# Sample rows of the last output tile spread over four partition quarters, and the last full tile's norm step split by columns

## The edit

1. The sample tile's four column blocks go to four quarters of the partitions of one bank: block cg to partitions 32cg to 32cg + 31 of `pE[0]`. TensorE's loop has the weight row kk outside and cg inside. The tile lives in `xq`, 128 partitions by 512 columns, loaded in eight pieces.
2. A LayerNorm row now lies on four partitions. Vector takes mean and variance for each partition, turns the variance into the mean square, and TensorE adds the four quarters of each row with a 128x128 fp32 matrix `qmask` of 0.25 and 0, into two columns of `pE[1]`. Vector copies these back, forms the negative variance, and goes on with the two norm steps over 512 columns, with gain and bias in the same layout (`lnGq`, `lnBq`, from the new input `plq`).
3. For tile 7 the second norm step is split: Vector does columns 1024 to 2047, ScalarE and GpSimd columns 0 to 1023. The two halves are stored apart.
4. SP loads what the samples need after the loads of its second round (`load_samples`, 11 transfers), and the old load of the sample tile goes. The samples are stored in one transfer; the host puts the quarters back in order.

The core of the diff:

```diff
+        def load_samples():
+            sp.dma_start(out=lnGq[:], in_=plqd[:, 0:512]).then_inc(lnq_ld, 16)
+            sp.dma_start(out=lnBq[:], in_=plqd[:, 512:1024]).then_inc(lnbq_ld, 16)
+            sp.dma_start(out=qmask[:], in_=plqd[:, 1024:1152]).then_inc(lnbq_ld, 16)
+            for cg in range(4):
+                for b in range(2):
+                    sp.dma_start(out=xq[32 * cg + 16 * b:32 * cg + 16 * b + 16, :],
+                                 in_=x1s[1088 + 32 * b:1104 + 32 * b, 512 * cg:512 * cg + 512]).then_inc(xq_ld, 16)
...
+            if n == 7:
+                sp.wait_ge(ne_dve, 1)
+                sp.dma_start(out=y_p[r0:r0 + 1017:8, 1024:2048], in_=x32e[n % 3][:, 1024:2048]).then_inc(y_st[n % 3], 16)
                 sp.wait_ge(ne_pool, n + 1)
+                sp.dma_start(out=y_p[r0:r0 + 1017:8, 0:1024], in_=x32e[n % 3][:, 0:1024]).then_inc(y_st[n % 3], 16)
+                return
...
+            if n == 1:
+                load_samples()
+        sp.wait_ge(nq_dve, 1)
+        sp.dma_start(out=y_s, in_=xq[:]).then_inc(ys_st, 16)
...
+            if tile is None:
+                pe.wait_ge(ze_dve, 4 * (n - 1) + 1)
+                pe.wait_ge(h_pool, 4 * n + 4)
+                for kk in range(16):
+                    for cg in range(4):
+                        ins = pe.matmul(pE[0][32 * cg:32 * cg + 32, :], lhsT=hs[:, kk, :],
+                                        rhs=Wk[kk][:, cg * 512:(cg + 1) * 512], start=(kk == 0), stop=(kk == 15))
+                ins.then_inc(ye_pe, 1)
+                pe.wait_ge(lnbq_ld, 32)
+                pe.wait_ge(stq_dve, 3)
+                pe.matmul(pE[1][:, 0:2], lhsT=qmask[:], rhs=mvq[:], start=True, stop=True).then_inc(sumq_pe, 1)
+                continue
...
+            w = 2048 if n < 7 else 1024
+            act.wait_ge(ste_dve, 4 * n + 4)
+            act.activation(out=x32e[n % 3][:, 0:w], in_=x32e[n % 3][:, 0:w], func=AF.Copy,
+                           scale=rstde[:, 0:1]).then_inc(sce_act, 1)
+        act.wait_ge(allq_dve, 2)
+        act.activation(out=sdq[:], in_=nvq[:], func=AF.Sqrt, bias=epst[:], scale=-1.0).then_inc(sdq_act, 1)
...
-        if used is not None and n < 8:
+        if used is not None and n < 7:
             return
...
+            cs = slice(1024, 2048)
+        dve.scalar_tensor_tensor(out=zb[0:m, cs], in0=zb[0:m, cs], scalar=rstd[0:m, 0:1], in1=lnB[0:m, cs],
                                  op0=OP.mult, op1=OP.add).then_inc(norm_dve, 1)
...
+        def sample_tail():
+            dve.wait_ge(ye_pe, 33)
+            dve.wait_ge(xq_ld, 128)
+            dve.scalar_tensor_tensor(out=xq[:], in0=xq[:], scalar=ALPHA, in1=pE[0][:], op0=OP.mult, op1=OP.add
+                                     ).then_inc(zq_dve, 1)
...
```

More of the change, by code:

```diff
@@ L627, in sync_engine @@
         next_cn(4)
-        for n in range(9):
+        for n in range(8):
             if n + 5 < 8:
@@ L638, in sync_engine @@
         sp.wait_ge(ut_st, 48)
-        for i in range(3):
-            sp.wait_ge(y_st[i], xe_loaded(6 + i))
+        sp.wait_ge(y_st[0], 48)
+        sp.wait_ge(y_st[1], 64)
+        sp.wait_ge(y_st[2], 32)
+        sp.wait_ge(ys_st, 16)
     def pe_project(n, out, lhsT, rhs, done_sem):
@@ L895, in tensor_engine @@
                     if cg == 0 and kk % 4 == 0:
-                        pe.wait_ge(h_pool, 4 * n + (kk // 4 + 1 if tile is not None else 4))
-                    ins = pe.matmul(pE[cg][0:m, :], lhsT=h_tile(kk), rhs=Wk[kk][:, cg * 512:(cg + 1) * 512],
+                        pe.wait_ge(h_pool, 4 * n + kk // 4 + 1)
+                    ins = pe.matmul(pE[cg][:], lhsT=h_tile(kk), rhs=Wk[kk][:, cg * 512:(cg + 1) * 512],
                                     start=(kk == 0), stop=(kk == 15))
@@ L1351, in vector_engine @@
         dve.wait_ge(mrs_dve, 1)
-        for n, tile in enumerate(TILES_E):
+        def sample_tail():
[3 more added lines that the diff above has]
+                                     ).then_inc(zq_dve, 1)
+            dve.wait_ge(zq_dve, 1)
+            dve.bn_stats(out=sttq[:], in_=xq[:]).then_inc(stq_dve, 1)
+            dve.wait_ge(stq_dve, 1)
+            dve.bn_aggr(out=mvq[:], in_=sttq[:]).then_inc(stq_dve, 1)
+            dve.wait_ge(stq_dve, 2)
+            dve.scalar_tensor_tensor(out=mvq[:, 1:2], in0=mvq[:, 0:1], scalar=mvq[:, 0:1], in1=mvq[:, 1:2],
+                                     op0=OP.mult, op1=OP.add).then_inc(stq_dve, 1)
+            dve.wait_ge(sumq_pe, 1)
+            dve.tensor_copy(out=allq[:], in_=pE[1][:, 0:2]).then_inc(allq_dve, 1)
+            dve.wait_ge(allq_dve, 1)
+            dve.scalar_tensor_tensor(out=nvq[:], in0=allq[:, 0:1], scalar=allq[:, 0:1], in1=allq[:, 1:2],
+                                     op0=OP.mult, op1=OP.subtract).then_inc(allq_dve, 1)
+            dve.wait_ge(lnq_ld, 16)
+            dve.scalar_tensor_tensor(out=xq[:], in0=xq[:], scalar=allq[:, 0:1], in1=lnGq[:],
+                                     op0=OP.subtract, op1=OP.mult).then_inc(rq_dve, 1)
+            dve.wait_ge(sdq_act, 1)
+            dve.reciprocal(out=rstdq[:], in_=sdq[:]).then_inc(rq_dve, 1)
+            dve.wait_ge(rq_dve, 2)
+            dve.wait_ge(lnbq_ld, 32)
+            dve.scalar_tensor_tensor(out=xq[:], in0=xq[:], scalar=rstdq[:, 0:1], in1=lnBq[:],
+                                     op0=OP.mult, op1=OP.add).then_inc(nq_dve, 1)
+        for n in range(8):
             if n + 2 < 9:
                 scaled(n + 2)
-            vector_tail(n, 32 if tile is None else 128, pE, x32e[n % 3], lnGe, lnBe, stte,
-                        mve, sde, rstde, ye_pe, xe_ld[n % 3], xe_loaded(n), lne_ld, 16, ze_dve, ste_dve, sde_act, ne_dve, sce_act)
+            vector_tail(n, 128, pE, x32e[n % 3], lnGe, lnBe, stte, mve, sde, rstde, ye_pe, xe_ld[n % 3], xe_loaded(n),
+                        lne_ld, 16, ze_dve, ste_dve, sde_act, ne_dve, sce_act)
+        sample_tail()
     def load_wa(wb, half):
@@ L1584 @@
     plb = np.ascontiguousarray(np.broadcast_to(np.asarray(post_ln_b, f)[:, None, :], (2, 128, 2048)))
+    quarters = lambda v: np.repeat(np.asarray(v, f)[1].reshape(4, 512), 32, axis=0)
+    plq = np.ascontiguousarray(np.concatenate([quarters(post_ln_g), quarters(post_ln_b), np.tile(0.25 * np.eye(32, dtype=f), (4, 4))], axis=1))
     ident = np.eye(128, dtype=f)
@@ L1642 @@
     y_prompt = np.concatenate([R[c]["y_p"] for c in range(NCORES)], axis=0)[None]
-    y_sample = np.concatenate([R[c]["y_s"] for c in range(NCORES)], axis=0)
+    y_sample = np.concatenate([R[c]["y_s"].reshape(4, 2, 16, 512).transpose(1, 2, 0, 3).reshape(2, 16, 2048)
+                               for c in range(NCORES)], axis=0)
     nkp = R[7]["nk_p"].reshape(1, 1, 128, 8, 64)
```

66 lines of the change are left out of this document (31 added, 35 removed).

## The program it belongs to

```python
def layer_norm(x, g, b):
    mu = jnp.mean(xf, axis=-1, keepdims=True)
    var = jnp.mean(jnp.square(xf - mu), axis=-1, keepdims=True)
    y = (xf - mu) * lax.rsqrt(var + LN_EPS) * g + b

def conv_tail(u_padded, g, w_dw, b_dw, ln_g, ln_b, w_out):
    c = depthwise_conv(u_padded, w_dw)          # width 31
    c = layer_norm(c + b_dw, ln_g, ln_b)
    return (silu(c) * silu(g)) @ w_out

xp = layer_norm(DEEPNORM_ALPHA * xp + yp, post_ln_g[i], post_ln_b[i])   # prompt, 8192 rows
xs = layer_norm(DEEPNORM_ALPHA * xs + ys, post_ln_g[i], post_ln_b[i])   # samples, 16 x 16 rows
```

## Where the time went without the edit

| | us |
|---|---|
| median of 3 runs | 1131.17 |
| lowest and highest run | 1130.41, 1254.86 |
| profiled execution, its time | 1131.51 |
| span of its slowest core (core 5) | 1130.5 |
| spans of the eight cores | 1124.2 to 1130.5 |

### Its profile

One profiled execution on the slowest core, in us unless ns is written; L12 is line 12 of the kernel. 1 busy time (PEld: TensorE's weight loads), 2 busy tenths in 40 slices (PEclk: granted clock), 3 DMA queues, 4 the chain that ended last, 5 costly groups with the idle time before them and its releaser, 6 DMA issues.

```text
span 1130.5 us, 21304 instructions; the slowest of 8 cores (1124.2 to 1130.5 us)
## 1 busy us (share of the span) xinstructions
PE 1076.5 (95%) x7248; PEld 603.8 (53%) x7248; DVE 586.8 (52%) x1172; ACT 456.4 (40%) x1052; POOL 390.0 (34%) x408
## 2 busy tenths in 40 slices
PE   3999999999999999999999999999999996979995
PEld 1554444445555564444566666666666665534442
DVE  0321566676878824766621322323232344579997
ACT  1321465666555511222222232323233334757782
POOL 2220111122233231000025454555454575316664
PEclk9999999999999999999999999999999998989998
DMA  9996651364951487334629999989777689774432
GB/s 140 165 156 88 104 76 22 56 88 67 147 76 16 61 216 120 146 144 149 139 55 131 125 116 115 113 103 110 94 102 100 89 111 108 146 208 148 159 144 94
DMA packets 126007, 128.49 MB, mean 114 GB/s; under 512 B 54895, under 2 KB 119151, under 8 KB 120847
## 3 DMA queue, kind: packets, MB, share of 16 engines
q0 software_dynamic: 66784, 70.26, 47.9%
q1 hardware_dynamic: 59117, 56.87, 18.7%
HBM read 168.80 MB, written 24.99 MB: 171 GB/s over the span
## 4 chain that ended last, share of the span: by engine, by line
PE 78%; DMA 7%; DVE 6%; issue 5%; ACT 2%; SPq 1%; POOL 1%; DVEq 0%; ACTq 0%; POOLq 0%
PE psA L659 25%; PE pC L773 11%; PE pa L791 10%; PE pb L791 10%; PE pg L791 9%; PE pc L804 3%; DMA W<-waout 3%; DMA xb<-xcat 2%; PE pS L677 2%; DVE x32e L1112 2%; PE pOD L695 2%; DMA cw<-cwin 2%; DVE zt L1331 1%; PE pE L897 1%; ACT zt L1058 1%
## 5 line engine op out<-in xcount | busy, mean ns | idle before, releaser
L659 PE MATMUL psA<-W,B 128*128 128x512 bf16 x896 | 204.4, 382 | 8.4 <-DMA W<-wina 6.9
L1450 POOL TENSOR_TENSOR E<-cmask,wp 128x640 bf16<-128x640 bf16 x128 | 163.3, 1296 | 78.5 <-PE pc L804 77.7
L659 PEld LDWEIGHTS psA<-W,B 128*128 128x128 bf16 x896 | 83.9, 98 | 110.5 <-issue 18.3
L791 PE MATMUL pa<-x1T,cw 128*128 128x368 bf16 (+1 forms) x768 | 127.9, 318 | 2.0 <-DMA cw<-cwin 1.7
L791 PE MATMUL pb<-x1T,cw 128*128 128x368 bf16 (+1 forms) x768 | 127.9, 318 | 0.0
L659 PE MATMUL psA<-B,W 128*128 128x368 bf16 x768 | 125.9, 319 | 0.0
L791 PE MATMUL pg<-x1T,cw 128*128 128x368 bf16 (+1 forms) x720 | 119.4, 318 | 0.0
L1252 DVE SCALAR_TENSOR_TENSOR S<-pc,consts_sb,S 128x140 f32<-128x140 f32 x128 | 40.6, 359 | 123.8 <-ACT sq L1008 123.4
L791 PEld LDWEIGHTS pa<-x1T,cw 128*128 128x128 bf16 x768 | 73.6, 97 | 45.3 <-issue 2.3
L791 PEld LDWEIGHTS pb<-x1T,cw 128*128 128x128 bf16 x768 | 74.0, 97 | 43.6
L659 PEld LDWEIGHTS psA<-B,W 128*128 128x128 bf16 x768 | 72.2, 98 | 46.9 <-issue 6.3
(11 more groups left out here) (170 smaller groups left out, 1557.9 us busy)
## 6 DMA issues: line engine op xcount, KB each, us to landing
W<-wina POOLq DMA_DIRECT2D x20, 1024.0 KB, 17.7
cw<-cwin POOLq DMA_DIRECT2D x13, 1536.0 KB, 19.1
x32c<-xcat SPq DMA_DIRECT2D x9, 1024.0 KB, 5.6
x1s<-x32c SPq DMA_DIRECT2D x9, 1024.0 KB, 4.0
x32e<-x1s SPq DMA_DIRECT2D x8, 1024.0 KB, 5.3
y_p<-x32e SPq DMA_DIRECT2D x8, 1024.0 KB, 4.0
xb<-xcat POOLq DMA_DIRECT2D x10, 512.0 KB, 27.2
Up<-Ust SPq DMA_DIRECT2D x128, 36.0 KB, 3.1
```

Of the source, the lines that this page charges most:

```text
L659: ins = pe.matmul(psA[c % 2][:, 0:cols], lhsT=lhsT(kk), rhs=rhs(kk), start=(kk == 0), stop=(kk == 15))
L791: ins = pe.matmul(phases(p[it % 2], n), lhsT=W[:, kk % 4 * 128:kk % 4 * 128 + 128], rhs=x1T[:, kk, :, t0:t0 + n], start=(kk == 0), stop=(k ...
L1450: pool.tensor_tensor(out=E4[k % NE][:], in0=cmask[:].unsqueeze(1).unsqueeze(3).broadcast_to([128, 5, 16, 8]), in1=wp[ct % 3][:, k % 8, :]. ...
```

## Timing with the edit

Change in run time: -0.8%.

| | before, us | changed, us | ratio, 95% interval |
|---|---|---|---|
| median of the fast runs | 1131.17 | 1121.62 | 0.992 (0.9908 to 0.9932) |
| lowest run | 1130.41 | 1121.05 | |
| profiled execution | 1131.51 | 1122.94 | |
| span of its slowest core | 1130.5 | 1121.9 | |

One of the four executions of the kernel before was slow (1254.86 us) and is left out here.

A forecast was written before the change was run, and what follows sets the result against it. It took a chain of waits in the last 25 us as the bound: sample matmuls, vector tail, stores. Savings of 6.24 us to the drain, 1.46 in the tail and 0.2 at the store gave 7.9: 1123.3 us, range 1120 to 1129.

The forecast's parts named there:

- Part 1: Sample matmuls: different quarters run side by side, ending near 1109.9 to 1113.4, before the vector engine comes at 1114.25.
- the two rates: Sample matmuls: four at a time, 3.5 us in all, or two at a time, 7.0 us; both give the same sum.
- Rival (a): Sample matmuls don't run side by side and end at 1120.40 as before; 2.0 us saved, 1129.2 us; chance 0.09.
- (b): Sample matmuls run alone, each behind its bare weight load, 20.8 us; slower, 1136.0 us; chance 0.02.
- (c): Sample matmuls run side by side but with bare weight loads, 10.3 us; 1125.5 us; chance 0.06.
- Part 2: Last full tile's split second norm step: GpSimd ends 3.15 us sooner, the vector engine pays 1.19 us; sample drain at 1114.25.
- Part 3: Sample tail from drain to vector end: 5.4 us instead of 6.86, with the small product waiting for GpSimd; end at 1119.65.
- handover to TensorE: Sample tail, between the small product and the fp32 matmul: 0.26 us.
- the fp32 matmul: Sample tail, matmul of two fp32 columns, not in the trace: 0.45 us, between 0.169 and 0.68.
- Part 4: Final sample store, one 256 KB transfer instead of two: lands in 2.8 us, between 2.6 and 4.0; span 1122.6.
- Part 5: Eleven loads added on SP's queue at the second tile, 4.4 to 16.8 us of issues: cost zero.

The follow-up runs named there:

- the exchanged loops: Changed kernel with TensorE's two loops exchanged, sixteen matmuls of one quarter and then sixteen of the next; ratio 0.9944 to the kernel before, 2.7 us above the changed kernel.

## Looking back

### Why the prediction was right, and where it was off

**Direction and size.** The predicted 1123.3 us is 1.7 above the measured 1121.62, inside the stated range. The predicted gain of 7.9 us stands beside 8.6 between the profiled spans, 9.6 between the medians and 8.6 on the second chip.

**Part 1, the matmuls.** They run side by side, at the upper of the two rates between which I had taken neither. On a core at full clock the choice wouldn't have mattered: the vector engine came 7.96 us after the first of them on the second chip (1102.74 to 1110.70), and 7.0 us would have been in time. On the profiled core, where they began late, it came after 6.64 us, and 7.0 would have cost 0.4. What a later end costs, the runs show: the exchanged loops, at 11.43 us, made it wait 3.60 and cost 2.7, and three times the matmuls made it wait 2.65. Rival (a), no overlap, falls by the 3.63 us. Rivals (b) and (c), bare weight loads, fall as well: first the rows, 64 matmuls with 64 loads at 0.216 us a group of four, over 10.5 us in the run with three times as many; then the rule of the Trainium skill (TensorE: Matmul & The Clock Gate, Part 3) by which a load overlaps running matmuls only in another row group. All loads here use all rows. On this the measurement decides against the page; rival (c) would have put 10.3 us where 3.6 are. The kernel before had it already, with 0.219 us for each sample matmul and its load of all rows.

**Part 2, the split.** The half step's start and end were forecast as 1113.12 and 1114.25 for the drain; they are 1113.21 and 1114.41, as the half step took 1.28 us and not half of 2.34. That the split pays only behind the shortened matmuls is shown by the two halves run apart: 1.0001 alone, and 3 to 4 us lost without it. The reason that the prediction gave for its worth was incomplete. It said that tile 7's store would land last, near 1123.8. In the run the sample store landed last, delayed by that store, and a second cost that the prediction named only for the small product, the wait for GpSimd, hit the next operation for 3.66 us.

**Part 3, the tail.** Predicted from drain to vector end 5.40, measured 5.31. The small product ends with GpSimd's addition (1116.77 and 1116.75), as predicted, and no longer waits when its second tensor input goes. The terms of unseen operations came out as: handover to TensorE 0.15 instead of 0.26 (1116.77 to 1116.92), the fp32 matmul 0.56 instead of 0.45. That the two errors cancel is luck. The matmul's size is a matter of the clock, which the prediction left out: the granted clock was 0.50, the lower level of 1.2 GHz, in these 0.56 us, after 5.51 us without a matmul, and the same matmul took 0.35 us at a granted clock of 1.00 in the run with three times the matmuls, after 2.43 us without one.

**Part 4, the store: the term that was mis-sized.** "So between 2.6 and 4.0; I take 2.8": it took 2.0, below the lower bound. I had read the 2.6 us of two transfers of 128 KB as a floor for one of 256 KB. The run with two transfers shows that it isn't one: split, the same store ends 3.2 us after the vector end again. From the vector end to the end of the span are 2.18 us where 2.95 were forecast, 0.8 less; the vector end itself came 0.07 late (1119.72 for 1119.65), so the span was missed by 0.7.

**Part 5, the added loads.** They cost nothing, as forecast. Eleven issues took SP from 1042.17 to 1048.41, 6.2 us, between the 4.4 and 16.8 of the prediction, and tile 7's results were issued 5 us later (1048.57 against 1043.33 for the first of the two loads). They landed 5.5 us after their issue, and the first reader started at 1069.61 without a wait.

**Not foreseen.** On the profiled core tile 7's matmuls ended 3.3 us later than before, after the long stretch below the full clock, and TensorE, not GpSimd, was the last to be ready for the sample matmuls. GpSimd, the last block's drain and the norm step behind it:

```profile
1106.24 4.57 POOL L1585 TENSOR_TENSOR x32e<-x32e,lnBe 128x2048 f32<-128x2048 f32 x1
...
1108.32 0.69 DVE L1146 SCALAR_TENSOR_TENSOR x32e<-x32e,pE 128x512 f32<-128x512 f32 x1 [2.34 <-PE pE L932]
...
1110.28 2.67 DVE L1156 SCALAR_TENSOR_TENSOR x32e<-x32e,mve,lnGe 128x2048 f32<-128x2048 f32 x1
```

The step ended at 1112.95, as before at 1112.88, and so the forecast times behind it held. But it did so by luck: it began 3.3 us later and stood only 0.3 us for GpSimd instead of 3.5, so TensorE's delay just filled the wait that had been there. A little more of it would have moved the end.

### What to carry to other kernels

Matmuls of 32 output rows each, put on four partition quarters, ran nearly four times as fast here (3.63 us for 13.99), if no quarter got a long run ahead of the others; the gain then goes as far as the next engine in line, so ask when that one comes. Beside a long GpSimd operation, keep operations with two SBUF tensor inputs off a vector engine's critical path, down to those of one column: halve the GpSimd operation, or use per-partition scalars. And end a program with one transfer rather than two: it was 1.0 us here.

### What the runs showed of the hardware that I had not expected

- Matmuls of different output quarters, all with 128 rows, go four at a time, and their order in the program matters only from a certain run length: 3.63 us interleaved, 3.67 in runs of four, 11.43 in runs of sixteen.
- A vector operation of 128x1 took 3.66 us behind GpSimd's 4.49 us; with one tensor input and two per-partition scalars, 0.27 us under a running one.
- The fp32 matmul of two columns took 0.56 us at a granted clock of 0.50, behind 5.51 us without matmuls, and 0.35 at 1.00, behind 2.43.
- In one execution four cores had a granted clock of 0.92 over 65 us of busy TensorE and the other four 1.00, with the same program.
- One store of 256 KB over 128 partitions landed in 2.0 us, two of 128 KB over 64 partitions in 2.4 each, and behind a store of 1024 KB the one of 256 KB took 3.5.
